# Slots of a mixture-of-experts step: running counts by a scan, tile experts across partitions, one-hots with two scalars

**Profile.** The page is one execution under the profiler, slowest core; times in us unless marked ns, Lnnn a source line. Parts: engine busy times, 40 slices in busy tenths (PEclk is TensorE's granted clock), DMA queues, the critical chain, the costliest instruction groups (busy, mean ns, idle before and its releaser), DMA issues.

```text
span 9764.5 us, 145524 instructions
## 1 busy us (share of the span) xinstructions
PE 9096.3 (93%) x43664; PEld 7051.4 (72%) x43665; DVE 6981.1 (71%) x11348; ACT 5257.4 (54%) x7987; POOL 714.8 (7%) x667
## 2 busy tenths in 40 slices
PE   8989979987799699679999999999999999999995
PEld 6768868873487578557777777777777777777774
DVE  4444445553487466478888888888888888888885
ACT  2223336661222344227666676666766667666674
POOL 1100000000110000000000000000000000000001
PEclk9999989998899899789999999999999999999998
DMA  8421133334343322112333233332343343333233
GB/s 291 147 85 73 71 109 124 123 125 165 111 165 129 129 97 99 53 73 88 125 124 129 86 127 105 127 107 86 128 134 116 93 139 126 106 106 128 86 128 89
DMA packets 282743, 1135.77 MB, mean 116 GB/s; under 512 B 43891, under 2 KB 53222, under 8 KB 242726
## 3 DMA queue, kind: packets, MB, share of 16 engines
q1 hardware_dynamic: 161238, 734.21, 20.4%
q0 software_dynamic: 68720, 245.96, 10.2%
q10 hardware_dynamic: 52704, 154.62, 4.5%
HBM read 2748.02 MB, written 297.71 MB: 312 GB/s over the span
## 4 chain that ended last, share of the span: by engine, by line
PE 55%; DMA 1%; issue 0%; ACT 0%; POOLq 0%; DVE 0%; POOL 0%; ACTq 0%; DVEq 0%
PE ex_hps L3021 25%; PE ex_yps L3021 17%; PE ex_hps L3033 11%; PE ex_tps L3009 3%; DMA out<-ex_y,ex_to 1%; DMA ex_xg<-x_rows,ex_idx 0%; ACT ex_to L2859 0%; DMA ex_gt<-slot_gates 0%; POOLq L2659 0%; DVE ex_y L2969 0%; ACT ex_xT_hi L2870 0%; POOLq L2814 0%; POOL ex_tbl L2784 0%; POOLq L2801 0%; ACTq L2859 0%
## 5 line engine op out<-in xcount | busy, mean ns | idle before, releaser
L2929 DVE TENSOR_TENSOR ex_w_lo<-ex_w,ex_w_hi 128x1024 fp32r<-128x1024 f32 x1800 | 2078.0, 1217 | 50.9 <-ACT ex_w_hi L2846 40.4
L2846 ACT ACTIVATE ex_w_hi<-ex_w 128x1024 fp32r<-128x1024 f32 x1800 | 1842.1, 1055 | 292.4 <-PE ex_hps L3021 260.7
L2936 DVE TENSOR_TENSOR ex_w_lo<-ex_w,ex_w_hi 128x1024 fp32r<-128x1024 f32 x1192 | 1431.2, 1221 | 88.7 <-ACT ex_w_hi L2854 14.8
L2854 ACT ACTIVATE ex_w_hi<-ex_w 128x1024 fp32r<-128x1024 f32 x1192 | 1266.7, 1063 | 333.4 <-PE ex_hps L3021 226.5
L3021 PE MATMUL ex_hps<-ex_w_hi,ex_xT_hi 128*128 128x512 f32 x3600 | 1123.2, 393 | 0.0
L3021 PE MATMUL ex_hps<-ex_w_lo,ex_xT_hi 128*128 128x512 f32 x3600 | 1111.9, 390 | 0.0
L3021 PE MATMUL ex_hps<-ex_w_hi,ex_xT_lo 128*128 128x512 f32 x3600 | 1108.9, 389 | 0.0
L3033 PE MATMUL ex_hps<-ex_w,ex_xT 128*128 128x512 f32 x2400 | 1056.6, 593 | 2.1 <-ACT ex_xT_hi L2870 1.6
L3033 PEld LDWEIGHTS ex_hps<-ex_w,ex_xT 128*128 128x128 f32 x2400 | 455.7, 190 | 518.3 <-issue 505.0
L3021 PEld LDWEIGHTS ex_hps<-ex_w_hi,ex_xT_lo 128*128 128x128 f32 x3600 | 675.9, 188 | 144.1
L3021 PEld LDWEIGHTS ex_hps<-ex_w_lo,ex_xT_hi 128*128 128x128 f32 x3600 | 675.8, 188 | 142.4
(11 more groups left out here) (460 smaller groups left out, 14013.3 us busy)
## 6 DMA issues: line engine op xcount, KB each, us to landing
ex_w<-in_exp_w SPq DMA_DIRECT2D x648, 2048.0 KB
ex_w<-in_exp_w SPq DMA_DIRECT2D x644, 1024.0 KB
ex_b<-in_exp_b SPq DMA_DIRECT2D x162, 1024.0 KB
ex_b<-in_exp_b SPq DMA_DIRECT2D x161, 512.0 KB
dl_qkv<-z_rows SPq DMA_DIRECT2D x96, 512.0 KB
mx_h<-h_rows SPq DMA_DIRECT2D x66, 512.0 KB, 4.3
p_x<-in_x_prompt SPq DMA_DIRECT2D x64, 512.0 KB
out<-in_cache_swa_k SPq DMA_DIRECT2D x8, 4080.0 KB
```

What stands on the lines that cost most here:

```text
L2846: act.activation(w_hi[:, u % RING, :], unit1(u), ACT.Copy).then_inc(u1_hi, 1)
L2854: act.activation(w_hi[:, (U1 + k) % RING, :], w2_sb[:, k, :], ACT.Copy).then_inc(u2_hi, 1)
L2929: dve.tensor_tensor(w_lo[:, u % RING, :], unit1(u), w_hi[:, u % RING, :], ALU.subtract).then_inc(u1_lo, 1)
L2936: dve.tensor_tensor(w_lo[:, (U1 + k) % RING, :], w2_sb[:, k, :], w_hi[:, (U1 + k) % RING, :], ALU.subtract).then_inc(u2_lo, 1)
```

**Starting point.**

| what | us |
|---|---|
| median of three runs | 9771.94 |
| profiled execution, its own time | 9766.06 |
| its span | 9764.5 |
| PE / DVE / ACT busy in the span | 9096.3 / 6981.1 / 5257.4 |
| first instruction of `slots` (POOL memset, L2515), at | 4097.11 |
| first VectorE operation of `slots` (L2535), at | 4101.92 |
| last GpSimd operation ahead of it (L2524), at and for | 4098.85, 0.29 |
| scan over 32 experts (L2564), one operation | 0.23 |
| addition of 32 elements (L2552), one operation | 0.19 |
| reduction over 4,224 contiguous elements (L2576) | 4.55 |
| low one-hots of a turn (L2609), mean of 33 | 0.69 |
| copy of the finished table out of PSUM (L2622), at | 4268.31 |
| first matmul of `experts` (L3033), at | 4289.74 |

**Reference program.**

```python
logits = (xb @ p['router_w'] + p['router_b']).astype(jnp.float32)
top_v, top_i = lax.top_k(logits, TOP_K)          # 4 of 32 experts
gates = jax.nn.softmax(top_v, axis=-1)
eid = top_i.reshape(-1)
order = jnp.argsort(eid)
eid_s = eid[order]
tok = order // TOP_K
sizes = jnp.bincount(eid, length=N_EXPERTS).astype(jnp.int32)
h = lax.ragged_dot(xb[tok], p['w1'], sizes) + p['b1'][eid_s]
...
```

**Change tried.** The sum of a token's four choices is made by three additions instead of a reduction. The counts are copied out of PSUM in the order expert, tile, and one scan (state times `fresh`, plus count, where `fresh` is zero at each expert's first tile) gives running counts that include the tile itself; TensorE's `before` matrix is lowered by one on GpSimd to take that back. The expert of a slot tile is found with tile numbers on the partitions, in two columns, once for the tile and once for the tile ahead of it, and is stored to DRAM by two transposing transfers. The high one-hots are made by eight operations with two scalars from memory instead of four operations with one scalar and a broadcast operand, and VectorE's loop over the turns is unrolled.

```diff
-        cnt = ph.sb("cnt", [P, NT, NE])
-        base = ph.sb("base", [P, NT + 1, NE])
+        cnt = ph.sb("cnt", [P, NE, NT])
+        fresh = ph.sb("fresh", [P, NE, NT])
+        upto = ph.sb("upto", [P, NE, NT])
...
-            sp.dma_start(TE.unsqueeze(0), te_i[:, :, :]).then_inc(stored, 16)
+            for c, n in enumerate((P, NTL - P)):
+                sp.dma_start(TE[:, c * P:c * P + n].rearrange("r p -> p r"), te_i[0:n, :, c],
+                             allow_slow_non_contiguous=True).then_inc(stored, 16)
...
+            for c in range(2):
+                pool.iota(tile_no[:, c, :], [[P, 2]], base=-c, channel_multiplier=1, allow_small_or_imprecise_dtypes=True)
+            pool.memset(fresh[:, :, :], 1.0)
...
+            pool.memset(fresh[:, :, 0], 0.0)
+            pool.drain()
+            pool.tensor_tensor(before[:, :], before[:, :], ones[:, :], ALU.subtract)
...
-            dve.tensor_reduce(hit[:, :, :], hot[:, :, :].rearrange("p (t k) e -> p t e k", k=TOPK), AX.X, ALU.add
-                              ).then_inc(hits, 1)
+            dve.tensor_tensor(hit[:, :, :], hot[:, 0:NK:TOPK, :], hot[:, 1:NK:TOPK, :], ALU.add)
+            dve.drain()
+            dve.tensor_tensor(hit[:, :, :], hit[:, :, :], hot[:, 2:NK:TOPK, :], ALU.add)
+            dve.drain()
+            dve.tensor_tensor(hit[:, :, :], hit[:, :, :], hot[:, 3:NK:TOPK, :], ALU.add).then_inc(hits, 1)
...
-                dve.tensor_copy(cf[:, i * N3:(i + 1) * N3], c_ps[i][:, 0:N3])
+                dve.tensor_copy(cnt[:, :, i * NT // 3:(i + 1) * NT // 3].rearrange("p e t -> p t e"),
+                                c_ps[i][:, 0:N3].rearrange("p (t e) -> p t e", e=NE))
...
-            with dve.Fori(0, NT) as t:
-                dve.tensor_tensor(base[:, bass.ds(t + 1, 1), :], base[:, bass.ds(t, 1), :],
-                                  cnt[:, bass.ds(t, 1), :], ALU.add)
-                dve.drain()
+            dve.tensor_tensor_scan(*(x[:, :, :].rearrange("p e t -> p (e t)") for x in (upto, fresh, cnt)), 0.0,
+                                   ALU.mult, ALU.add)
+            dve.drain()
...
-            dve.tensor_tensor(pos[:, :, :], pos[:, :, :], base[:, 0:NT, :], ALU.add)
+            dve.tensor_tensor(pos[:, :, :], pos[:, :, :], upto[:, :, :].rearrange("p e t -> p t e"), ALU.add)
...
-            dve.tensor_tensor(ends[:, :, :], it_[:, :].unsqueeze(2).to_broadcast([1, NTL, NE]),
-                              end[0:1, :].unsqueeze(1).to_broadcast([1, NTL, NE]), ALU.is_ge)
-            dve.drain()
-            dve.tensor_reduce(te_f[:, 0, :], ends[:, :, :], AX.X, ALU.add)
...
+            for c in range(2):
+                dve.tensor_tensor(ends[:, c, :, :], tile_no[:, c, :].unsqueeze(2).to_broadcast([P, 2, NE]),
+                                  end[:, :].unsqueeze(1).to_broadcast([P, 2, NE]), ALU.is_ge)
+            dve.drain()
+            dve.tensor_reduce(owner[:, :, :], ends[:, :, :, :], AX.X, ALU.add)
...
+            dve.tensor_copy(te_f[:, 0, :], owner[:, 0, :])
+            dve.tensor_tensor(owner[:, 1, :], owner[:, 0, :], owner[:, 1, :], ALU.not_equal)
+            dve.drain()
+            dve.tensor_tensor(te_f[:, 1, :], te_f[:, 1, :], owner[:, 1, :], ALU.max)
...
                 for k in range(TOPK):
-                    ins = dve.scalar_tensor_tensor(hot_high[:, t.p, k, :, :],
-                                                   i_high[:, :].unsqueeze(1).to_broadcast([P, 2, NTL]),
-                                                   high_f[:, bass.ds(t.t * TOPK + k, 1)],
-                                                   tg[:, bass.ds(t.t * TOPK + k, 1), :].rearrange("p o c -> p (o c)")
-                                                   .unsqueeze(2).to_broadcast([P, 2, NTL]), ALU.is_equal, ALU.mult)
+                    i = t.t * TOPK + k
+                    for c in range(2):
+                        ins = dve.tensor_scalar(hot_high[:, t.p, k, c, :], i_high[:, :], high_f[:, i:i + 1],
+                                                tg[:, i, c:c + 1], ALU.is_equal, ALU.mult)
                 ins.then_inc(hot_ready, 1)
 
-            all_steps(dve, NT, one_hots)
+            for t in range(NT):
+                one_hots(at(dve, t))
```

More of the change, by code:

```diff
@@ L2469, in slots @@
         ie = ph.sb("ie", [P, NE])
-        it_ = ph.sb("it", [1, NTL])
         hot = ph.sb("hot", [P, NK, NE])
@@ L2489, in slots @@
         tbl = ph.sb("tbl", [P, NTL], I32)
-        ends = ph.sb("ends", [1, NTL, NE])
-        te_f = ph.sb("te_f", [1, 3, NTL])
-        te_i = ph.sb("te_i", [1, 3, NTL], I32)
+        tile_no = ph.sb("tile_no", [P, 2, 2])
+        ends = ph.sb("ends", [P, 2, 2, NE])
+        owner = ph.sb("owner", [P, 2, 2])
+        te_f = ph.sb("te_f", [P, 3, 2])
+        te_i = ph.sb("te_i", [P, 3, 2], I32)
         tok = ph.sb("tok", [P, NT])
@@ L2510, in _ @@
             sp.dma_start(GT, held[:, 1, :]).then_inc(stored, 16)
-            sp.wait_ge(stored, 48)
+            sp.wait_ge(stored, 64)
         @block.gpsimd
@@ L2518, in _ @@
             pool.iota(ie[:, :], [[1, NE]], base=0, channel_multiplier=0, allow_small_or_imprecise_dtypes=True)
-            pool.iota(it_[:, :], [[1, NTL]], base=0, channel_multiplier=0, allow_small_or_imprecise_dtypes=True)
+            for c in range(2):
+                pool.iota(tile_no[:, c, :], [[P, 2]], base=-c, channel_multiplier=1, allow_small_or_imprecise_dtypes=True)
+            pool.memset(fresh[:, :, :], 1.0)
             for ap, pattern, own, first_ in ((tok, [[P, NT]], 1, 1), (i_low, [[1, P]], 0, 0), (i_high, [[1, NTL]], 0, 0),
@@ L2539, in _ @@
             dve.drain()
-            dve.tensor_reduce(hit[:, :, :], hot[:, :, :].rearrange("p (t k) e -> p t e k", k=TOPK), AX.X, ALU.add
-                              ).then_inc(hits, 1)
-            dve.memset(base[:, 0, :], 0.0)
+            dve.tensor_tensor(hit[:, :, :], hot[:, 0:NK:TOPK, :], hot[:, 1:NK:TOPK, :], ALU.add)
[3 more added lines that the diff above has]
+            dve.tensor_tensor(hit[:, :, :], hit[:, :, :], hot[:, 3:NK:TOPK, :], ALU.add).then_inc(hits, 1)
             dve.wait_ge(ranked, 1)
-            cf = cnt[:, :, :].rearrange("p t e -> p (t e)")
             pf = pos[:, :, :].rearrange("p t e -> p (t e)")
             for i in range(3):
-                dve.tensor_copy(cf[:, i * N3:(i + 1) * N3], c_ps[i][:, 0:N3])
+                dve.tensor_copy(cnt[:, :, i * NT // 3:(i + 1) * NT // 3].rearrange("p e t -> p t e"),
+                                c_ps[i][:, 0:N3].rearrange("p (t e) -> p t e", e=NE))
                 dve.tensor_copy(pf[:, i * N3:(i + 1) * N3], r_ps[i][:, 0:N3])
             dve.drain()
-            with dve.Fori(0, NT) as t:
-                dve.tensor_tensor(base[:, bass.ds(t + 1, 1), :], base[:, bass.ds(t, 1), :],
-                                  cnt[:, bass.ds(t, 1), :], ALU.add)
-                dve.drain()
-            dve.tensor_scalar(n_f[:, :], base[:, NT, :], float(P - 1), None, ALU.add)
+            dve.tensor_tensor_scan(*(x[:, :, :].rearrange("p e t -> p (e t)") for x in (upto, fresh, cnt)), 0.0,
+                                   ALU.mult, ALU.add)
+            dve.drain()
+            dve.tensor_scalar(n_f[:, :], upto[:, :, NT - 1], float(P - 1), None, ALU.add)
             dve.drain()
@@ L2591, in _ @@
             dve.drain()
-            dve.tensor_tensor(ends[:, :, :], it_[:, :].unsqueeze(2).to_broadcast([1, NTL, NE]),
-                              end[0:1, :].unsqueeze(1).to_broadcast([1, NTL, NE]), ALU.is_ge)
+            for c in range(2):
+                dve.tensor_tensor(ends[:, c, :, :], tile_no[:, c, :].unsqueeze(2).to_broadcast([P, 2, NE]),
+                                  end[:, :].unsqueeze(1).to_broadcast([P, 2, NE]), ALU.is_ge)
             dve.drain()
-            dve.tensor_reduce(te_f[:, 0, :], ends[:, :, :], AX.X, ALU.add)
+            dve.tensor_reduce(owner[:, :, :], ends[:, :, :, :], AX.X, ALU.add)
             dve.drain()
-            dve.tensor_scalar(te_f[:, 2, :], te_f[:, 0, :], float(NE), None, ALU.is_lt)
+            dve.tensor_scalar(te_f[:, 2, :], owner[:, 0, :], float(NE), None, ALU.is_lt)
             dve.drain()
-            dve.tensor_scalar(te_f[:, 0, :], te_f[:, 0, :], float(NE - 1), None, ALU.min)
-            dve.memset(te_f[:, 1, :], 1.0)
+            dve.tensor_scalar(owner[:, :, :], owner[:, :, :], float(NE - 1), None, ALU.min)
+            dve.tensor_scalar(te_f[:, 1, :], tile_no[:, 0, :], 0.0, None, ALU.is_equal)
             dve.drain()
-            dve.tensor_tensor(te_f[:, 1, 1:NTL], te_f[:, 0, 1:NTL], te_f[:, 0, 0:NTL - 1], ALU.not_equal)
+            dve.tensor_copy(te_f[:, 0, :], owner[:, 0, :])
+            dve.tensor_tensor(owner[:, 1, :], owner[:, 0, :], owner[:, 1, :], ALU.not_equal)
+            dve.drain()
+            dve.tensor_tensor(te_f[:, 1, :], te_f[:, 1, :], owner[:, 1, :], ALU.max)
             dve.drain()
```

**Outcome.** New time over old: 0.9973, so close to no change.

Over ten runs the changed kernel took 9742.62 us (median; 9733.47 to 9754.00), the kernel before 9771.35 us (9766.32 to 9775.63). The ratio is 0.9973 with a 95% interval of 0.9965 to 0.9981: 28.7 us less by the medians, 19 to 34 us by the interval. The time lies in the forecast range, 5.6 us above the forecast value.

A forecast was written before the change was run, and what follows sets the result against it. VectorE's serial chain in the slots stage, which runs alone between barriers, was taken to shorten the span one for one: 3.5 + 22.2 - 1 + 10.3 = 35 us, to 9737 us, range 9726 to 9749.

The forecast's parts named there:

- the running counts: Slots stage, VectorE: one scan of 1,056 elements (2.4 us) replaces 33 dependent additions (24.6 us); 22.2 us gone.
- The expert of a tile: Slots stage: work on one partition, 13.35 us, spread over 128 partitions takes 2.4 us and 0.6 stays; 10.3 us gone.
- The scattered store: Slots stage: the scattered 4-byte store of the table has some 85 us of one-hots to hide under.
- The sum of a token's choices: Slots stage: three additions of about 3.7 us in all replace one strided reduction of 7.30 us; 3.5 us gone.
- The price of transposing: Slots stage: transposed copies out of PSUM and the transposed read in the next addition give back an estimated 1 us.
- The one-hots: Slots stage: four operations per turn become eight; taken at zero, between about 5 us gone and 7 us more.
- The branch with 7 us: One-hots: if the second scalar adds 0.06 us to each operation, the turn is 2.9 us and 7 us come.
- the two large terms: Slots stage: 22.2 us gone from the running counts and 10.3 us from finding the expert of a tile.
- the zero for the one-hots: One-hots: no change taken, between about 5 us gone if PE binds and 7 us more if the second scalar costs.

**Why the prediction was right, and where it missed by 6 us.**

**The main cause is the removed loop over the running counts.** 33 additions of 32 elements each, in a loop, took 24.57 us; one scan over 1,056 elements and its drain take 2.44 us, 22.1 us less. The scan put alone into the kernel before made it 21.1 us faster (9748.53 us, ratio 0.9981), of 28.7 us that the whole change brought. The prediction named 24.6 us going and 2.4 us coming, and both were right. Its size for the scan came from a scan of 32 elements that took 0.23 us where an addition took 0.19, which it read as two clocks per element; 1,056 elements took 2.36 us, about 2.1 ns for each element more than 32 (2.36 less 0.23 us over 1,024), where an addition takes 1.04 ns (1.25 less 0.19 us). The Trainium skill, "DVE: opcode table, instruction layouts, handler registers and perf-mode slots", section "6. Datapath and trigger behaviour", says that the built-in scan runs at half throughput; this trace agrees, with 2.36 us against 1.26 us for an addition of the same size.

**What made the loop dear was left unsaid, and it was the loop.** The prediction called the additions dependent, which is true but was not the price. With the 33 additions merely written out, still dependent and drained, they took 9.11 us in place of 24.57. So 15.5 us of the 22.1 were the loop's overhead, which the timeline of before shows as 0.56 us of idle "issue" ahead of nearly every 0.19 us addition. Whether the branch or the addresses computed at run time cost it was not tried.

**The expert of a tile: right.** The comparison and the reduction over 5,184 elements ran on one partition, 5.55 and 5.54 us. Over 128 partitions the whole part went from 12.75 to 1.97 us, 10.8 us less, forecast 10.3. The scattered store of its result, 486 values of 4 bytes, hides behind the one-hots, as forecast, and hardly needs to: it is issued at 4136.16 us, and the DMA engines are busy only from about 4137.0 to 4137.8 us.

**The sum of a token's choices: right.** One reduction of 7.30 us became three additions of 1.26 us; the part lost 3.4 us, forecast 3.5.

**The price of transposing: right.** The copies out of PSUM went from 0.51 to 0.76-0.78 us, the addition with the transposed read from 1.25 to 2.04 us. The two stretches lost 1.0 us net, forecast 1. The Trainium skill, "Vector Engine (DVE) Microarchitecture Reference", section "5.2 Measured stream behaviour on trn2", gives 1.73 ns per column where one source hops 4 KiB with every element and the others are contiguous. Here one source hops 33 words of 4 bytes with every element: the 2.04 us over 1,056 columns, less the 0.16 us that the 1.25 us addition spends beside its columns, are 1.78 ns per column, so the trace comes close to that figure with a far shorter hop.

**The one-hots: the step that failed.** The prediction took them at zero, between 5 us less (if eight operations cost 0.22 us each, as with one scalar from memory) and 7 us more (if the second scalar adds 0.06 us). The second was the case: a scalar from memory costs 0.061 us in each operation, measured in groups of 16 operations that differ in nothing else, and two cost 0.122. Eight operations at 0.274 us and the low one-hot at 0.60 make a turn of 2.79 us, over the 2.45 us that TensorE needs. With the four wide operations put back in the changed kernel the stretch took 88.93 us instead of 96.82. So the eight operations lose 7.9 us, the written-out turns win 1.7 us back, and the one-hots came out 6.2 us longer. The branch with 7 us should have carried the weight: the trace of before had the price of one scalar, about 0.07 us (0.305 us with it, 0.234 us for an operation over the same 162 columns with constants, on one partition), and nothing in it showed a second scalar read for nothing. The prediction also read the turn of before too long: its 2.67 us are the mean from the first matmul to the copy of the table (4180.3 to 4268.31, 33 turns), with the slow start in it, while two turns further on take 5.21 us, 2.61 each. Whether 5 us would have gone with a single scalar was not tried.

**The sum.** By stages it is -30.3 us, not -35: the one-hots give back 6.2 us, and the counting matmuls took 1.5 us less, as they were granted a higher clock in the profiled execution (0.72 against 0.56), which the change does not set (below). The other terms together are within 0.1 us of the forecast. Without those 1.5 us the stage gives 28.8 us, beside 28.7 us by the medians of the timed runs. That these two meet so closely is in part luck: the two profiled executions differ by 32.6 us in their spans, as the changed kernel reached the stage 4.4 us earlier and took 2.0 us more behind it, in phases that the change does not touch. That the time lies near the forecast rests on the two large terms, the running counts and the expert of a tile; the zero for the one-hots was a value between two cases and not worked out.

**What to carry to other kernels.**

A loop of tiny operations on VectorE is paid by the turn: here 0.75 us for a 0.19 us addition, 0.27 us once written out, and a scan over all of it beats both. The loop over the one-hots, with ten operations and 5.2 us in a pass, cost only 1.7 us over its 16 passes. Work on one partition is worth spreading as long as its result is small to store. A narrower or faster form of an operation is not free when it doubles the count: before splitting one wide operation in two, add the fixed part (here an estimate of 0.07 us: 0.153 us from start to start over 162 columns and 0.111 us, (1.86 - 0.198) / 15, over 81) and 0.06 us for every scalar read from memory, and compare the turn with that of the engine which waits for it.

**What the runs showed of the hardware that was not expected.**

The counting matmuls come behind some 20 us in which TensorE is idle, and how soon its granted clock rises from 0.5 (1.2 GHz) in them changes from one execution to the next. The same stretch, from the first counting matmul to the first copy out of PSUM, in four of the six kernels, each row from its own windows view (stretch, its length, busy times of PE, PEld, DVE, ACT and POOL, granted clock, DMA share, GB/s). Before:

```profile
4114.42:4121.24 6.82, 6.82 (x13) 4.11 (x14) 0.00 (x0) 0.00 (x0) 0.00 (x0) 0.56 0.00 0
```

After:

```profile
4106.25:4111.55 5.30, 5.30 (x13) 3.35 (x14) 0.00 (x1) 0.00 (x0) 0.00 (x0) 0.72 0.00 0
```

The kernel before with the scan alone, in which VectorE marks and sums ahead of this stretch as before:

```profile
4115.87:4121.26 5.39, 5.34 (x13) 3.38 (x14) 0.00 (x0) 0.00 (x0) 0.00 (x0) 0.71 0.00 0
```

The changed kernel with the 128 operations added far behind this stretch:

```profile
4109.79:4116.55 6.76, 6.75 (x13) 4.10 (x14) 0.00 (x0) 0.00 (x0) 0.00 (x0) 0.56 0.00 0
```

The changed kernel ran the same matmuls behind the same work in 5.30 us and in 6.76 us, so these 1.5 us do not come from the change. The idle time ahead does not sort the four: 22.0 and 18.7 us came before the slow ones, 18.2 and 21.6 us before the fast ones. The other two kernels are fast: 5.34 us after 21.6 us of idleness in the kernel before with its additions written out, 5.33 us after 18.2 us in the changed kernel with the wide one-hots. Among the three kernels that sum by the reduction, and among the three that sum by additions, the slow one is the one that idled about half a microsecond longer (22.0 against 21.6 and 21.6; 18.7 against 18.2 and 18.2); six executions do not show whether that is more than chance. What decides when the clock rises was not tried.

The start of the stage moves between executions as well: its first instruction comes between 4092.74 us (the changed kernel) and 4099.7 us (the changed kernel with the wide one-hots) in the six kernels, whose phases ahead of it are the same. So a part of this size is compared by its own stretches, and not by times from the start of the span.
